# The norm's weights spread from one row, weight loads behind the tokens, and sums of squares on GpSimd, in a hybrid decoder layer

**Profiler page.** The page is one execution under the profiler, slowest core; times in us unless marked ns, Lnnn a source line. Parts: engine busy times, 40 slices in busy tenths (PEclk is TensorE's granted clock), DMA queues, the critical chain, the costliest instruction groups (busy, mean ns, idle before and its releaser), DMA issues.

```text
span 1445.5 us, 25256 instructions; the slowest of 8 cores (1431.6 to 1445.5 us)
## 1 busy us (share of the span) xinstructions
PE 1337.2 (93%) x8918; PEld 795.4 (55%) x8918; DVE 825.2 (57%) x1782; ACT 625.6 (43%) x1269; POOL 107.0 (7%) x153
## 2 busy tenths in 40 slices
PE   1799999999998888888999899999999998999996
PEld 1465555666665555544656566665666643444442
DVE  4457785555556665665367986655756265211217
ACT  4468774475545577573455334433443110000004
POOL 0100000000011121120000000000110000000000
PEclk9889999999999999999999999999999999999999
DMA  9846543434122113106558789989997558222225
GB/s 260 172 106 139 119 89 64 74 59 79 43 45 46 30 31 59 30 10 130 113 113 163 146 182 173 199 167 176 201 186 159 117 117 237 59 58 58 59 58 237
DMA packets 72303, 164.98 MB, mean 114 GB/s; under 512 B 4042, under 2 KB 39242, under 8 KB 66804
## 3 DMA queue, kind: packets, MB, share of 16 engines
q0 software_dynamic: 20160, 81.93, 34.8%
q1 hardware_dynamic: 51648, 81.05, 19.2%
q10 hardware_dynamic: 372, 0.38, 0.1%
HBM read 218.48 MB, written 27.32 MB: 170 GB/s over the span
## 4 chain that ended last, share of the span: by engine, by line
PE 73%; DVE 8%; DMA 7%; ACT 5%; issue 4%; SPq 0%; DVEq 0%; ACTq 0%
PE ps L464 51%; PE ps L1295 14%; DMA s_Sf<-scr 2%; DMA s_big<-xs 2%; DMA s_Sf<-xs 2%; ACT s_gi L782 1%; DMA s_post<-sssm 1%; DVE s_post L829 1%; DVE s_gi L844 1%; DMA ssm_smp<-s_post 1%; PE ps L338 1%; PE ps L679 1%; DVE s_post L986 1%; ACT s_Sb L1364 1%; DVE s_Sf L864 1%
## 5 line engine op out<-in xcount | busy, mean ns | idle before, releaser
L464 PE MATMUL ps<-s_big,s_Wp 128*128 128x352 bf16 x4992 | 777.5, 316 | 8.4 <-DVE s_tsb L1150 5.0
L464 PEld LDWEIGHTS ps<-s_big,s_Wp 128*128 128x128 bf16 x4992 | 490.6, 99 | 275.2 <-issue 10.3
L531 DVE SCALAR_TENSOR_TENSOR s_big<-s_big,s_cvec 128x1040 f32<-128x1040 f32 (+1 forms) x132 | 173.2, 1312 | 50.7 <-ACT s_big L505 40.9
L464 PE MATMUL ps<-s_post,s_Wp 128*128 128x512 bf16 x640 | 146.6, 389 | 2.6 <-DVE s_ss L312 2.6
L986 DVE SCALAR_TENSOR_TENSOR s_post<-s_Sf,s_smp_f,s_post 128x128 f32<-128x128 f32 x256 | 88.9, 347 | 79.2 <-DMA s_Sf<-scr 39.6
L443 POOL DMA_DIRECT2D s_Wp<-w_cols x124 | 66.0, 534 | 862.2 <-PE ps L464 825.1
L1295 PE MATMUL ps<-s_Wp,s_gi 128*128 128x512 bf16 x512 | 112.9, 383 | 5.4 <-DVE s_gi L1083 5.4
L1295 PE MATMUL ps<-s_Wp,s_post 128*128 128x512 bf16 x512 | 111.5, 379 | 0.0
L464 PEld LDWEIGHTS ps<-s_post,s_Wp 128*128 128x128 bf16 x640 | 62.9, 100 | 77.6 <-issue 9.8
L1364 ACT ACTIVATE s_Sb<-s_big 128x2048 bf16<-128x2048 f32 x6 | 11.5, 1911 | 205.6 <-DVE s_big L1330 205.6
L975 ACT ACTIVATE s_post<-s_post,s_smp_f 128x128 f32<-128x128 f32 x256 | 86.5, 391 | 25.9 <-DMA s_post<-sssm 18.7
(11 more groups left out here) (231 smaller groups left out, 1281.9 us busy)
## 6 DMA issues: line engine op xcount, KB each, us to landing
s_Wp<-w_cols POOLq DMA_DIRECT2D x124, 512.0 KB, 7.3
ssm_smp<-s_post SPq DMA_DIRECT2D x16, 1024.0 KB, 11.2
s_Wp<-w_out POOLq DMA_DIRECT2D x7, 2048.0 KB, 13.5
s_gi<-xs SPq DMA_DIRECT2D x12, 1024.0 KB, 8.7
s_Sf<-scr SPq DMA_DIRECT2D x16, 512.0 KB, 13.8
s_big<-xs SPq DMA_DIRECT2D x6, 1024.0 KB, 23.9
y_own<-s_big SPq DMA_DIRECT2D x6, 1024.0 KB, 3.9
s_Sf<-xs SPq DMA_DIRECT2D x2, 1024.0 KB, 15.1
```

The source lines that it names most:

```text
L464: ins = e.matmul(bank(bk)[:, 0:c1 - c0], lhsT=Wslot[s][:, kt, :], rhs=src[:, kt, c0:c1], start=(kt == 0), stop=(kt == 15))
L531: e.scalar_tensor_tensor(out=acc[rb][:, lo:hi], in0=raw[rb][:, i + lo:i + hi], scalar=cw(i, ct), in1=acc[rb][:, lo:hi], op0=ALU.mult, op1= ...
```

**Timings so far.**

- time, median of 3 runs: 1449.51 us (1447.92 to 1450.92)
- profiled execution: time, span of its slowest core: 1447.04 us, 1445.5 us
- spans of the 8 cores: 1431.6 to 1445.5 us
- busy: TensorE, VectorE, ScalarE, GpSimd: 93%, 57%, 43%, 7%
- 0 to 40 us: TensorE busy, DMA engines' busy share, moved: 7.46 us, 0.94, 266 GB/s
- 900 to 1000 us: TensorE busy, DMA engines' busy share, moved: 97.32 us, 0.93, 185 GB/s
- 1215 to 1260 us: TensorE busy: 45.00 us

**Task.**

```
def rmsnorm(x, g):
    return x * rsqrt(mean(x * x, -1) + EPS) * g

hn = rmsnorm(u, norm_w)
z_ssd, xbc, dt_raw, z_sc, b_sc, c_sc, h_sc = split(hn @ w_in)
xs, bm, cm = split(silu(causal_dwconv(xbc) + bias))
y = ssd(xs, softplus(dt_raw + dt_bias), -exp(a_log), bm, cm) + d_skip * xs
y_ssd = rmsnorm(y * silu(z_ssd), ssd_norm_w)
y_sc = rmsnorm(b_sc * causal_dwconv(c_sc * h_sc) * silu(z_sc), sc_norm_w)
u = u + concat([y_ssd, y_sc]) @ w_out
out = rmsnorm(u, final_norm_w)
```

**Modification.** The norm's weights are loaded as one row of 2,048 numbers; TensorE spreads it over 128 partitions with four float32 matmuls against a row of ones, and ScalarE copies them out of PSUM, ahead of the first tile's square. The constants and this row are issued before the first tile, six tiles before the two small vectors. ScalarE runs a square root on a dummy column first. The first weights wait: job 0 for tile 3 to land, job 1 for tile 5, job 2 and the small `w_dt` for tile 7. The sums of squares are kept in float32 by GpSimd, tile after tile; TensorE adds over partitions once for each half, four matmuls in place of 64. The buffers of the kept sums share space with older arrays.

```
@@ zn_act, sc_square_act: squares into the same two buffers
-                    e.wait_ge(*pe_zn.at(k - 2))
+                    e.wait_ge(*pool_zn.at(k - 2))
...
-                    e.wait_ge(*pe_sum.at(f - 1, half))
+                    e.wait_ge(*pool_sq.at(f - 1, half))
@@ zn
+        def zn_pool(e, k):
+            if 0 <= k < 32:
+                half, i = k // 16, k % 16
+                kept = rstz[:, 512 * half:512 * (half + 1)]
+                e.wait_ge(*act_zn.at("square", k))
+                if i == 0:
+                    e.tensor_copy(out=kept, in_=sqz[k % 2]).then_inc(*pool_zn(k))
+                else:
+                    e.wait_ge(*pool_zn.at(k - 1))
+                    e.tensor_tensor(out=kept, in0=kept, in1=sqz[k % 2], op=ALU.add).then_inc(*pool_zn(k))
         def zn_pe(e, k):
-            if 0 <= k < 32:
-                half, i = k // 16, k % 16
-                e.wait_ge(*act_zn.at("square", k))
-                if k == 16:
+            if k in (16, 32):
+                half = k // 16 - 1
+                e.wait_ge(*pool_zn.at(k - 1))
+                if half:
                     e.wait_ge(*dve_zn.at("mean", 0))
-                e.matmul(bank(7), lhsT=onesb[:], rhs=sqz[k % 2], start=(i == 0), stop=(i == 15)).then_inc(*pe_zn(k))
+                e.matmul(bank(7), lhsT=onesf, rhs=rstz[:, 512 * half:512 * (half + 1)], start=True, stop=True).then_inc(*pe_zn(half))
@@ sc
-        def sc_sum_pe(e, f):
+        def sc_sum_pool(e, f):
             for half in range(2):
                 e.wait_ge(*act_sq.at(f, half))
                 if f == 0:
-                    e.wait_ge(*act_ssd.at("fin", 3))
-                e.matmul(bank(5 + half), lhsT=onesb[:], rhs=sqb[half], start=(f == 0), stop=(f == 15)).then_inc(*pe_sum(f, half))
+                    e.tensor_copy(out=ssum[half][:], in_=sqb[half]).then_inc(*pool_sq(f, half))
+                else:
+                    e.wait_ge(*pool_sq.at(f - 1, half))
+                    e.tensor_tensor(out=ssum[half][:], in0=ssum[half][:], in1=sqb[half], op=ALU.add).then_inc(*pool_sq(f, half))
+        def sc_sum_pe(e):
+            e.wait_ge(*act_ssd.at("fin", 3))
+            for half in range(2):
+                e.wait_ge(*pool_sq.at(15, half))
+                e.matmul(bank(5 + half), lhsT=onesf, rhs=ssum[half][:], start=True, stop=True).then_inc(*pe_sum(half))
@@ tensor_program
+            e.wait_ge(*d_cm.at())
+            e.wait_ge(*d_gbc.at())
+            for q in range(4):
+                ins = e.matmul(bank(q), lhsT=onesf[0:1, :], rhs=nw_row[:, 512 * q:512 * (q + 1)], start=True, stop=True)
+            ins.then_inc(*pe_init())
...
-                    if JOBS[j][0] == "H" and b == 0 and j > JS + 1:
-                        sc_sum_pe(e, JOBS[j][1] - 1)
-            sc_sum_pe(e, 15)
+            sc_sum_pe(e)
@@ scalar_program
+            e.wait_ge(*dve_init.at("ss"))
+            e.activation(out=ss[:, 4:5], in_=ss[:, 5:6], func=AF.Sqrt).then_inc(*act_init("table"))
             e.wait_ge(*d_cm.at())
             e.copy(out=identb[:], in_=identf).then_inc(*act_init("consts"))
+            e.wait_ge(*pe_init.at())
+            for q in range(2):
+                e.copy(out=gbc[:, 1024 * q:1024 * (q + 1)], in_=ps[:, 1024 * q:1024 * (q + 1)]).then_inc(*act_init("gbc", q))
@@ gpsimd_program
-            e.dma_start(out=wdt[:].rearrange("p k c -> p (k c)"), in_=w_dt).then_inc(*d_wdt.dma())
             for j in range(JP, JZ + 4):
+                if j < 3:
+                    e.wait_ge(*d_xin[(3, 1, 3)[j]].at((3, 5, 7)[j], 0))
                 if j == 2:
-                    e.wait_ge(*act_hn.at("square", 5))
+                    e.dma_start(out=wdt[:].rearrange("p k c -> p (k c)"), in_=w_dt).then_inc(*d_wdt.dma())
                 w_pool(e, j)
...
             for j in range(JS, JS + 64):
                 w_pool(e, j)
+                for b in range(3):
+                    zn_pool(e, 3 * (j - JS) - 12 + b)
+                if (j - JS) % 4 == 0 and j - JS >= 8:
+                    sc_sum_pool(e, (j - JS) // 4 - 2)
...
-            for p in range(1, 8):
+            sc_sum_pool(e, 14)
+            wout_pool(e, 1)
+            sc_sum_pool(e, 15)
+            for p in range(2, 8):
                 wout_pool(e, p)
@@ sync_program
-            hn_sp(e, 0)
             e.dma_start(out=cm[:], in_=cmat_d).then_inc(*d_cm.dma())
-            e.dma_start(out=gbc, in_=normw_bc).then_inc(*d_gbc.dma())
-            for t in range(1, 4):
+            e.dma_start(out=nw_row, in_=normw_row).then_inc(*d_gbc.dma())
+            for t in range(6):
                 hn_sp(e, t)
```

More of the change, by code:

```diff
@@ L91, in build @@
     w_out = din("w_out", [8, 128, 8192])
-    normw_bc = din("normw_bc", [128, D])
+    normw_row = din("normw_row", [1, D])
     fnormw_bc = din("fnormw_bc", [128, D])
@@ L141, in build @@
         act_init, dve_init = sig("act_init"), sig("dve_init")
-        act_hn, dve_hn, pe_tr = sig("act_hn"), sig("dve_hn"), sig("pe_tr")
+        act_hn, dve_hn, pe_tr, pe_init = sig("act_hn"), sig("dve_hn"), sig("pe_tr"), sig("pe_init")
         act_dt, dve_dt, pe_dt = sig("act_dt"), sig("dve_dt"), sig("pe_dt")
@@ L151, in build @@
         pe_smp, act_smp, dve_smp = sig("pe_smp"), sig("act_smp"), sig("dve_smp")
-        pe_sum, act_sq = sig("pe_sum"), sig("act_sq")
+        pe_sum, act_sq, pool_sq = sig("pe_sum"), sig("act_sq"), sig("pool_sq")
         act_gate, dve_gate = sig("act_gate"), sig("dve_gate")
         act_z, dve_z = sig("act_z"), sig("dve_z")
-        act_zn, dve_zn, pe_zn = sig("act_zn"), sig("dve_zn"), sig("pe_zn")
+        act_zn, dve_zn, pe_zn, pool_zn = sig("act_zn"), sig("dve_zn"), sig("pe_zn"), sig("pool_zn")
         act_norm, dve_norm, pe_norm = sig("act_norm"), sig("dve_norm"), sig("pe_norm")
@@ L174, in build @@
         gbc = gi[:, 0:4096].bitcast(F32)
+        nw_row = big[0:1, 0:4096].bitcast(F32)
         hnb = [gi[:, 12288 + 2048 * b:14336 + 2048 * b] for b in range(2)]
@@ L195, in build @@
         onesb = sb("onesb", [128, 128], BF16)
-        negacs = sb("negacs", [128, 8, 32], F32)
+        sums_a = sb("sums_a", [128, 512], F32)
+        sums_b = sb("sums_b", [128, 512], F32)
+        ssum = [sums_a, sums_b]
+        negacs = sums_a[:, 0:256].rearrange("p (c h) -> p c h", c=8)
         halo_f = sb("halo_f", [128, 2, 32], F32)
@@ L206, in build @@
         wdt = sb("wdt", [128, 16, 32], BF16)
-        dtP = sb("dtP", [128, 8, 32], F32)
-        dtaP = sb("dtaP", [128, 8, 32], F32)
+        dtP = sums_b[:, 0:256].rearrange("p (c h) -> p c h", c=8)
+        dtaP = sums_b[:, 256:512].rearrange("p (c h) -> p c h", c=8)
         dtO, dtaO = dtP, dtaP
@@ L211, in build @@
         dtS = sb("dtS", [16, 2, 32], F32)
-        sm = sb("sm", [128, 8, 32], F32)
+        sm = sums_a[:, 256:512].rearrange("p (c h) -> p c h", c=8)
         ss = sb("ss", [128, 8], F32)
@@ L315, in hn_dve @@
             if t == 0:
-                e.wait_ge(*d_gbc.at())
+                e.wait_ge(*act_init.at("gbc", 1))
             e.wait_ge(*dve_hn.at("rstd", t))
@@ L392, in sums_pe @@
         def sums_pe(e, part):
-            flat = dtaO[:].rearrange("p c h -> p (c h)")
+            flat = dtaO.rearrange("p c h -> p (c h)")
             if part == 0:
@@ L412, in sums_act @@
             if part == 0:
-                e.activation(out=sm[:], in_=sums7, func=AF.Exp).then_inc(*act_sums("end"))
+                e.activation(out=sm, in_=sums7, func=AF.Exp).then_inc(*act_sums("end"))
                 e.activation(out=cd_all, in_=bank(7)[:, 256:512].rearrange("p (c h) -> p c h", c=8), func=AF.Exp).then_inc(*act_sums("total"))
             elif part == 1:
-                e.activation(out=negacs[:], in_=sums7, func=AF.Copy, scale=-1.0).then_inc(*act_sums("negacs"))
+                e.activation(out=negacs, in_=sums7, func=AF.Copy, scale=-1.0).then_inc(*act_sums("negacs"))
                 e.activation(out=e_all, in_=sums7, func=AF.Exp).then_inc(*act_sums("e"))
@@ L425, in sums_dve @@
                 e.wait_ge(*act_sums.at("end"))
-                e.tensor_tensor(out=sm[:], in0=sm[:], in1=dtO[:], op=ALU.mult).then_inc(*dve_sums("w2"))
+                e.tensor_tensor(out=sm, in0=sm, in1=dtO, op=ALU.mult).then_inc(*dve_sums("w2"))
             else:
@@ L429, in sums_dve @@
                 e.tensor_tensor(out=halo_f[0:16, 0, :], in0=halo_f[0:16, 0, :], in1=dtH[:, 0, :], op=ALU.mult).then_inc(*dve_sums("hw2"))
-                e.tensor_scalar(out=acr, in0=negacs[:], scalar1=-1.0, scalar2=None, op0=ALU.mult).then_inc(*dve_sums("acs"))
+                e.tensor_scalar(out=acr, in0=negacs, scalar1=-1.0, scalar2=None, op0=ALU.mult).then_inc(*dve_sums("acs"))
                 for k, name in enumerate(("high", "mid", "low")):
@@ L573, in decay_act @@
             e.wait_ge(*pe_pre.at("decay"))
-            e.activation(out=sm[:].rearrange("p c h -> p (c h)"), in_=bank(5)[:, 0:256], func=AF.Exp).then_inc(*act_pre("decay"))
```

(31 more changed lines are left out.)

**Estimate beforehand.** Loading was taken to bound the first 40 us, TensorE (97% busy) the convolution stage, and a serial chain the end. Sum: 1449.5 - 4.5 - 13 + 1.5 = 1433.5 us; range 1427 to 1441.

**After the run.** About level: a run takes 0.44% less time than it did.

The changed kernel took 1444.71 us in the median against 1449.31 us of the kernel before in the same comparison; the ratio is 0.9956, interval [0.9939, 0.9973]. Measured again beside an experiment it took 1437.61 us, ratio 0.9931, [0.9913, 0.9948]. It is faster by 0.4 and 0.7% by these ratios, 6 and 10 us, where 16 us (1.1%) was forecast. The profiled execution took 1433.16 us, the shortest of its series, so its span must not be read as the typical time.

The account below looks back on a forecast made before the run.

Parts of the forecast that it names:

- The start: First 40 us, bound by loading: loads gone or moved behind the tiles gain 6.5 us; net 4.5 us earlier.
- The spread: At the start: four float32 matmuls and two copies put the first scaling at 16.5 to 18 us instead of 15.46.
- The sums: Convolution stage: 62 matmuls leaving TensorE give 14 us, waits some 4; float32 matmuls cost 2.2; net 13 us likely.
- the price of the chain: Serial chain at the end: two adds and slower float32 matmuls cost about 1.5 us more, all reaching the end.
- The rival as told: GpSimd's adds take over 3 us, weight loads come late, projections wait some 20 us: about 1455 us; chance of slower 0.04.

**Why the prediction was right in its direction and wrong in its size.**

The forecast was 1433.5 us, 16 us less than before, in a range of 1427 to 1441. The kernel took 1444.71 us, outside the range and 4.6 us less than before by the medians (ratio 0.9956, 6 us), and in a second comparison 1437.61 us (ratio 0.9931, 10 us). The main cause of the gain is the new start: with it alone the kernel took 1442.99 us, ratio 0.9944, the same gain as the whole change within the intervals. The main cause of the missing rest is that GpSimd's adds slow VectorE, on which TensorE waits: with each add cut to 8 of its 512 columns and all else kept, a core's median span (of the cores that kept their clock) fell by 13.8 us, from 1430.4 to 1416.6. On the slowest core, which sets the time, the order of two loads at the end cost a further 5 to 8 us. With the sums moved to GpSimd and the start left as it was, both losses together left 1446.42 us, ratio 0.9991.

- **The start: the mechanism as forecast, somewhat undersized.** The forecast had 4.5 us: 6.5 us from loads moved from in front of the tiles, with the wait for the second tile gone, less the price of spreading the weights' row. The spread took 7.16 us of TensorE and 1.93 us of ScalarE, the first scaling came at 16.23 us (forecast 16.5 to 18), the first projection 5.8 us earlier (40.35 to 34.52), and with the start alone a core's median span was 6.9 us shorter.

- **The sums: the step that failed is that GpSimd's adds, as they fit inside a block of 2.5 us, were put at nothing.** The forecast had 13 us from the matmuls that leave TensorE's stream. (Its own terms, 14 us of matmuls and 4 us of waits less 2.2 us of float32 matmuls, add up to 15.8 us; it gave no reason for the 14 and 13 that it wrote.) It asked only whether GpSimd is fast enough and whether the weight loads queued behind it come in time. An add took 1.25 us in the mean, not 0.9, and still kept up; no projection in the convolution stage waited for weights. What was left out is VectorE: its busy time rose from 825 to 857 us, and its two steps of the sample states from 347 and 293 ns to 384 and 354 ns in the mean of the whole kernel, and to 424 and 445 ns in the stretch that holds the first 36 of the adds. With the adds cut to 8 columns, everything else kept, the steps took 346 and 293 ns again. From the first to the sixth channel tile of the convolution stage TensorE needed 161.5 us before, 161.0 us after, and 152.2 us with the adds cut, so 9.3 us were won there, about as forecast for those matmuls and their waits, and 8.8 us given back. In that stretch TensorE waited 10.8 us for VectorE (which was busy for 37.8 of 41 us between the fifth tile and the sixth), and 5.1 us with the adds cut; the remaining 3 us are the same matmuls at a granted clock of 0.97 instead of 0.99, 150.2 against 147.0 us of busy time, so the waits cost about half as much again in clock here. Later, where only two adds come in the four weight jobs of a channel tile, the gain stayed: from the sixth to the eleventh channel tile 153.6 us before, 150.9 after. From the first channel tile to the last gate the best cores went from 489.9 to 483.6 us, 6.3 us instead of the forecast 13.

- **The Trainium skill bears on this.** Its page "SBUF — State Buffer", section "Who interferes with whom", says that a VectorE instruction with two inputs in SBUF contends with a GpSimd instruction that reads SBUF, and that one of them then waits for the other's end. The trace agrees, with the wait inside the instruction's own record: the steps above have two inputs in SBUF, a product of two SBUF operands that took 0.69 us before took 1.39 us beside the last pair of adds, and VectorE's products with one operand in PSUM stayed at 0.52 us. By that rule the question to ask of the change was how many of VectorE's instructions in that stage have two SBUF inputs.

- **The end: the price of the chain was nearly right.** The forecast put 1.5 us on the chain from the last gate over squares, adds, sums and roots to the last scaled tile, and said that all of it reaches the end, from the 5.45 us that TensorE waited for that tile in the profiled core before. On cores that wait for no load the chain grew from 37.9 to 39.9 us (start of ScalarE's last gate to start of the last scaled tile); before, most cores lost that much to a residual's load anyway, so the medians are 40.2 and 39.9 us, and the wait before was 0.9 to 5.5 us by core.

- **The end: the order of two loads was not seen.** TensorE's end of the first output piece releases the load of the third piece (4 MB in memory, 2 MB as bf16 in SBUF), and VectorE's last scaled tile releases the load of the last residual (1 MB). Before, the piece was issued first on all eight cores; in the changed kernel the two are issued within about two microseconds of each other, in either order. In two profiles of it the residual was issued first on 9 of 16 cores, and the stretch from the last gate to the first add of the third piece took 75.7 to 76.6 us (before: 76.7 to 80.2), so that none of the 1.5 us reached the end there; on the other 7 the piece came first, VectorE waited 15.7 to 18.1 us for the residual (before: 13.2 to 15.8), TensorE ran out of PSUM banks, and the stretch took 80.6 to 84.6 us. Since the slowest of eight cores counts, one such core is enough. With the piece held until the residual had landed, all cores took 75.9 to 77.2 us, a core's median fell from 1430.4 to 1425.2 us and, beside the changed kernel on one chip, from 1428.2 to 1424.5 us, and the slowest of eight took 1434.8 and 1432.9 us instead of 1442.6 and 1437.6 (of executions in which no core was held at a lower granted clock). The ratios to the kernel before, 0.9960 and 0.9908, have intervals too wide to show it by themselves.

- **The rival as told did not come.** It had GpSimd's adds, beside a busy VectorE, over 3 us each and the weight loads late; the adds took 1.25 us, and no projection waited for weights. It named the right two engines and put the price on the wrong one: VectorE paid it.

- **The slowest core.** The sum was worked out on one core's path, as if all eight moved alike. The cores' spans after are spread over 20 us (1419.5 to 1439.5 for the middle 80 of 100) where before it was 12.5 (1431.6 to 1444.1): a median core gained 7.8 us, the fast tenth 12 us, the slow tenth 4.6 us. What still differs between cores with the piece held lies before the first channel tile (which comes at 661.0 to 669.5 us) and between the eleventh one and the last gate, 171.6 to 187.5 us. No run was made for it, but the traces name the wait in the second: on the core with 187.5 us VectorE waited 31.8 us there for loads of the sample states and TensorE 10.9 us, mostly for VectorE; on one with 171.6 us VectorE waited 7.0 us and TensorE not at all.

**What to carry to other kernels.**

Before moving work to an idle GpSimd, list what VectorE does in the same stretch with two operands in SBUF, and how full it is there; that TensorE loses the instructions and GpSimd keeps its pace settles half of the sum. When a change shifts two engines against each other by a microsecond, look at which loads each of them releases and whether a large one can get in front of a small one that someone waits for; an order that matters should be made by a wait, not left to a race. Work out a multi-core time for the slowest core: a wait that hits half of the cores costs in nearly every execution.

**What the runs showed of the hardware.**

Two adds of GpSimd and a product of two SBUF operands on VectorE that falls beside them, in the changed kernel's timeline at the end (profiled core), and the same product before:

```profile
1161.54 1.41 POOL L1083 TENSOR_TENSOR s_sums_a<-s_sums_a,s_sq_b 128x512 f32<-128x512 f32 x1 [1.20 <-ACT s_sq_b L1073]
1162.12 1.39 DVE L1220 TENSOR_TENSOR s_sq<-s_smp_f 128x512 f32<-128x512 f32 x1 [0.17 <-DVE s_smp_f L1215]
1162.92 1.59 POOL L1083 TENSOR_TENSOR s_sums_b<-s_sums_b,s_sq_b 128x512 f32<-128x512 f32 x1
```

```profile
1174.04 0.69 DVE L1195 TENSOR_TENSOR s_sq<-s_smp_f 128x512 f32<-128x512 f32 x1 [0.17 <-DVE s_smp_f L1190]
```

The product takes twice its time and ends about 0.6 us after the first add.

VectorE's state steps of 0.35 and 0.29 us, with two SBUF operands, grew by 11 and 21% in the mean of a kernel with 74 us of GpSimd adds, and by 22 and 52% in the 161 us that hold most of these; products with one operand in PSUM did not grow at all (0.52 us). A 1 MB load issued 1.8 us behind one of 4 MB could be used 17.4 us after its issue, and 4.9 us after it when it was issued 0.9 us ahead. And the kernel with the quickest cores was the slowest in time: with the adds cut to 8 columns the cores that kept their clock took 1416.6 us, but in each of 13 executions others were granted less of TensorE's clock (0.81 for 161 us in the profiled one), and the kernel took 1457.69 us.
